# Thirty of 38 pairs of up-projection tiles by seven half-size products, with GpSimd making part of the low halves

## What was changed

`SEVEN` marks whole runs of pairs: 12 of 16 in the first feed-forward part, 9 of 11 pairs of gate and up tiles in the second, so 30 of 38 in place of 14. Of the low halves of a pair's seven weight operands, those numbered in `LOWS` are made by GpSimd, all others by VectorE as before: three in "up" and "times", five in "swish" (the gate). `cap` moves what is left of a pair's evictions to earlier places in the tiles that follow it.

```diff
-SEVEN = "----" "7-7-" "7-7-" "7-7-", "--7-" "7-7-" "7--"
+SEVEN = "----" "7777" "7777" "7777", "--77" "7777" "777"
+LOWS = {"up": (1, 3, 5), "swish": (0, 2, 3, 5, 6), "times": (1, 3, 5)}
...
-    def after_seven(self, g, hold=False):
-
-        left, self.left7, n, steps = self.left7, [], 0, list(g)
+    def after_seven(self, g, hold=False, cap=3):
+
+        left, self.left7, n, steps = [(min(at, cap), y) for at, y in self.left7], [], 0, list(g)
...
             yield from self.after_seven(self.residual("w_ff_down", "u1", range(8 * c, 8 * c + 8), "mix2" if c == 3 else None, "norm_mix_2",
-                                                      ("w_ff_up", 4096 - 128, 0)))
+                                                      ("w_ff_up", 4096 - 128, 0)), cap=1)
...
-            yield from self.after_seven(self.residual("w_down_2", "u2", range(8 * c, 8 * c + nt), "fin" if c == 2 else None, None, None))
+            yield from self.after_seven(self.residual("w_down_2", "u2", range(8 * c, 8 * c + nt), "fin" if c == 2 else None, None, None), cap=1)
...
                 order.append(("feed", (len(ops), self.lo_engine)))
+                if i in LOWS[p.ev]:
+                    self.pool_lows.add(len(ops))
                 p.ops[i] = len(ops)
...
+        for n, (kind, what) in enumerate(order):
+            if kind == "feed" and what[0] + 2 in self.pool_lows:
+                order[n] = kind, (what[0], "pool")
         return order
```

More of the change, by code:

```diff
@@ L454, in __init__ @@
         self.lo_engine = "dve"
-        self.nseven, self.left7, self.last7 = 0, [], {}
+        self.nseven, self.left7, self.last7, self.pool_lows = 0, [], {}, set()
     def paced(self, key, work, *chains):
```

## What the kernel has to compute

```python
# first block
h2 = rmsnorm(x, g_mlp_norm[l])
u = jax.nn.relu(jnp.einsum('bsd,df->bsf', h2, w_ff_up[l]))          # 1024 -> 4096
x = x + jnp.einsum('bsf,fd->bsd', u * u, w_ff_down[l])
...
# second block
gate, up = _split_cols(rmsnorm_2(x, norm_ffn[l]) @ w_gate_up[l], (D_FF_2, D_FF_2))   # 1024 -> 2 x 2816
x = x + (jax.nn.silu(gate) * up) @ w_down[l]
```

## The kernel as it stood

| | |
|---|---|
| time, median of 3 runs (lowest to highest) | 2165.33 us (2163.25 to 2165.59) |
| profiled execution: its span | 2163.6 us |
| TensorE matmul (PE) busy | 2145.8 us, 99% |
| weight loads (PEld) | 1765.8 us, 82% |
| VectorE (DVE) | 1256.1 us, 58% |
| ScalarE (ACT) | 1038.3 us, 48% |
| GpSimd (POOL) | 469.9 us, 22% |
| chain that ended last | PE 97%, DVE 1%, ACT 1%, DMA 1% |
| VectorE `wlo<-stage,whi` | 492 of them, 378.0 us, mean 787 ns |
| GpSimd `wlo<-stage,whi` | 176 of them, 239.7 us, mean 1371 ns |
| granted TensorE clock, mean | 0.998 |

### One profiled run, no edit

How to read it: one execution, slowest core, us unless ns; L and a number is a source line. 1 busy time by engine, 2 the same in 40 slices (tenths; PEclk the granted TensorE clock), 3 DMA queues, 4 the chain that set the end, 5 groups by cost and what they waited for, 6 DMA issues and landing times.

```text
span 2163.6 us, 33576 instructions
## 1 busy us (share of the span) xinstructions
PE 2145.8 (99%) x12460; PEld 1765.8 (82%) x12460; DVE 1256.1 (58%) x2298; ACT 1038.3 (48%) x1950; POOL 469.9 (22%) x372
## 2 busy tenths in 40 slices
PE   9999999999999999999999999999999999999998
PEld 7777778888888888878787887777788888888887
DVE  5535664445845546666767335665556458757464
ACT  6655653333534435456657433544435445434244
POOL 2443220001201102354555550000110001101001
PEclk9999999999999999999999999999999999999999
DMA  5223212333333323322222224222234322323332
GB/s 183 79 83 96 67 54 83 97 98 98 94 97 102 100 86 108 99 74 81 62 84 65 64 83 137 84 84 78 77 93 129 112 69 93 103 88 108 97 104 92
DMA packets 107218, 199.31 MB, mean 92 GB/s; under 512 B 11800, under 2 KB 13976, under 8 KB 106800
## 3 DMA queue, kind: packets, MB, share of 16 engines
q1 hardware_dynamic: 107056, 197.16, 29.3%
HBM read 194.97 MB, written 2.15 MB: 91 GB/s over the span
## 4 chain that ended last, share of the span: by engine, by line
PE 97%; DVE 1%; ACT 1%; DMA 1%; issue 0%; SPq 0%; DVEq 0%; ACTq 0%
PE bank L1258 25%; PE bank L1264 24%; PE bank L1260 24%; PE bank L1210 20%; PE bank L1213 3%; PE bank L1279 1%; PE bank L1282 1%; PE bank L1284 1%; DMA stage<-in_wall 0%; DMA x<-in_xT 0%; DVE fout L2277 0%; DVE acc L2277 0%; SPq L2988 0%; ACT sqb L1828 0%; ACT whi L1788 0%
## 5 line engine op out<-in xcount | busy, mean ns | idle before, releaser
L1788 ACT ACTIVATE whi<-stage 128x512 fp32r<-128x512 f32 x668 | 412.9, 625 | 383.9 <-PE bank L1264 331.1
L1258 PE MATMUL bank<-hh,whi 128*128 128x512 f32 x1456 | 585.9, 402 | 0.4 <-ACT bv L1879 0.3
L1264 PE MATMUL bank<-hh,wlo 128*128 128x512 f32 x1456 | 568.7, 391 | 0.4 <-DVE wlo L2277 0.4
L1260 PE MATMUL bank<-hl,whi 128*128 128x512 f32 x1456 | 568.1, 390 | 0.4 <-DVE hl L2280 0.3
L2277 DVE TENSOR_TENSOR wlo<-stage,whi 128x512 fp32r<-128x512 f32 x492 | 378.0, 787 | 63.9 <-ACT whi L1788 59.3
L1264 PEld LDWEIGHTS bank<-hh,wlo 128*128 128x128 f32 x1456 | 273.3, 188 | 60.1 <-DVE wlo L2277 1.5
L1258 PEld LDWEIGHTS bank<-hh,whi 128*128 128x128 f32 x1456 | 273.7, 188 | 58.1 <-issue 3.7
L1260 PEld LDWEIGHTS bank<-hl,whi 128*128 128x128 f32 x1456 | 274.0, 188 | 54.6 <-DVE hl L2280 1.7
L2867 POOL TENSOR_TENSOR wlo<-stage,whi 128x512 fp32r<-128x512 f32 x176 | 239.7, 1371 | 310.1 <-ACT whi L1788 309.7
L2277 DVE TENSOR_TENSOR x<-bank,x 128x512 f32<-128x512 f32 (+1 forms) x81 | 55.5, 685 | 170.3 <-PE bank L1264 170.2
L2867 POOL TENSOR_TENSOR acc<-acc,sqb 128x512 f32<-128x512 f32 x34 | 45.7, 1345 | 278.5 <-ACT sqb L1801 278.5
(11 more groups left out here) (448 smaller groups left out, 3987.3 us busy)
## 6 DMA issues: line engine op xcount, KB each, us to landing
stage<-in_wall SPq DMA_DIRECT2D x682, 256.0 KB, 2.7
gbc<-rows SPq DMA_DIRECT2D x8, 512.0 KB, 3.9
band<-in_toep SPq DMA_DIRECT2D x16, 256.0 KB, 3.5
x<-in_xT SPq DMA_DIRECT2D x8, 256.0 KB, 5.5
fb<-rowsf SPq DMA_DIRECT2D x8, 256.0 KB, 3.7
out_y<-fout SPq DMA_DIRECT2D x8, 256.0 KB, 2.6
memx<-in_memT SPq DMA_DIRECT2D x1, 1024.0 KB, 9.2
memx<-in_mem2T SPq DMA_DIRECT2D x1, 1024.0 KB, 4.8
```

Source lines behind the costliest of these rows:

```text
L1258: pe.matmul(o, wh, hi, start=j == 0, stop=False)
L1260: pe.matmul(o, wh, lo, start=False, stop=False)
L1264: i = pe.matmul(o, wl, hi, start=False, stop=end)
L1788: act.activation(k.whi[u % NSPLIT][:], k.source(u), ACT.Copy).then_inc(*up("whi", u))
```

## On the chip

The kernel now needs 2.8% more time.

| | before | after |
|---|---|---|
| time, median (lowest to highest), us | 2165.46 (2163.25 to 2166.04) | 2225.20 (2222.86 to 2225.65) |
| ratio to before, with 95% interval | | 1.0278 (1.0264 to 1.0293) |
| profiled execution: its span, us | 2163.6 | 2221.1 |

The change makes the kernel 60 us slower. First the page of the kernel after: busy time of the engines, the shares of the chain that ended last, and the costliest groups of low halves.

A forecast was written before the change was run, and what follows sets the result against it. TensorE was taken as the bound, gaining 13 us, but feeding by VectorE and GpSimd would outweigh it: the terms summed to +18 us, lowered to +11 us, so 2176 us, range 2155 to 2198.

The forecast's parts named there:

- what bounds, and what would replace it: TensorE bounds the kernel and would gain 13 us on sixteen more pairs; feeding by barely overlapping VectorE and GpSimd outweighs it.
- the price of a pair: VectorE and GpSimd together need about 12.1 us per "up" or "swish" pair, 13.4 per "times", against TensorE's 10.07.
- the slack: About 7 us of each run's work lies before its first product or after its last; four-pair "up" runs stay near 42 us.
- the discount: The summed loss of +18 us was lowered to +11 us for VectorE's own overlaps of PSUM reads and less blocking.
- The way to the other side: Blocking is partial or hides in buffer slack, TensorE stays the bound, most of 13 us arrives: 2154 us; faster 0.25.

## Review

### Why the prediction was right in direction and wrong in size

**The main cause.** A GpSimd operation on SBUF stops the VectorE operations that read two SBUF tiles, for as long as it runs: one that lasts 0.68 us alone took 1.80 us behind a GpSimd operation of 1.29 us. The change gives GpSimd 108 low halves in stretches where VectorE has little but such operations to do, so the two engines take turns, and TensorE waits. Moving one operand of VectorE's operations in the runs to PSUM, at equal count, order and waits, brought the time from 2224.44 us (the same instructions with that operand in SBUF) to 2177.45 us, 47.0 of the 59.7 us that the change lost. Some 5 to 7 of these 47 come and go with TensorE's clock (last section). With all low halves back on VectorE the kernel took 2185.14 us, 40.1 us less than with the change. Of what is left with the PSUM operand part is GpSimd's slowness itself: TensorE still waited 4.1 us for its low halves in the longest run. None of these kernels came down to the 2165.46 us before the change.

**Right: what bounds, and what would replace it.** The forecast said that TensorE alone would gain 0.81 us on each of 16 pairs, 13 us, and that the feeding would take this away and more, because GpSimd and VectorE hardly overlap. The second half held. The first is shown only for the first feed-forward part: with the PSUM operand a run of four "up" pairs by seven products took 40.86 us, where two such pairs and two ordinary ones had taken 41.96 us, and TensorE's own pace is 40.3 us (28 products of 1.44 us); with the change itself it took 47.62 us. In the second part TensorE never came to that pace, and no kernel measured here collected the 13 us.

**Right, in part by luck: the price of a pair.** From one blocked pair of operations before the change the forecast took 1.2 us for a GpSimd operation and 0.64 us for one of VectorE, hence 12.1 us for an "up" pair and 25.5 us for a gate and an up pair together. Below are, in the changed kernel, the third "up" pair of the first run and three such double pairs, and last a double pair of the kernel with the same instructions and the operand in SBUF (window, its length, busy time of TensorE, of its weight loads, of VectorE, ScalarE and GpSimd, the granted clock, DMA share, GB/s).

```profile
659.50:672.36 12.86, 10.85 (x86) 10.24 (x85) 12.16 (x16) 7.21 (x15) 6.77 (x5) 1.00 0.26 83
...
1977.13:2004.35 27.22, 23.44 (x171) 22.61 (x170) 23.62 (x32) 12.86 (x25) 15.98 (x10) 0.87 0.25 82
2004.35:2029.56 25.21, 21.22 (x171) 20.40 (x169) 24.05 (x30) 12.31 (x25) 16.01 (x10) 1.00 0.24 79
...
2123.11:2148.65 25.54, 21.52 (x170) 20.47 (x169) 24.38 (x31) 12.46 (x25) 15.99 (x10) 1.00 0.27 83
```

```profile
1976.62:2002.12 25.50, 21.52 (x171) 20.48 (x169) 24.34 (x31) 12.49 (x25) 15.99 (x10) 1.00 0.26 86
```

The double pairs take 25.2 to 25.5 us where the clock is 1.00, as forecast; where it fell to 0.87 one took 27.22 us. What makes up the time of a double pair was not taken apart. The "up" pair took 0.8 us more than forecast: VectorE was busy for 12.16 us and waited 0.70 us for a high half. That 12.16 is so near 12.1 is luck. The operations that the forecast had counted took 10.8 us, less than it said, and the additions that read PSUM, which it had not counted, took 1.3 us. The price of an "up" pair was thus 9 us too small over 12 pairs. The fallen clock, which the forecast did not have, added about 4 us: the runs of eight and of six pairs took 101.25 and 74.53 us, and 98.61 and 73.18 us in the kernel with the operand in SBUF, where the clock fell less.

**Wrong: the slack.** The step that failed said that about 7 us of each run's work lies before its first product or after its last, so that a run of four "up" pairs would come out near its old 42 us. Four steady pairs of 12.86 us would be 51.4 us and the run took 47.6, so 3.8 us lay outside. In the second part, at 25.5 us for a double pair and with the clock nearly full, it was 1.5, 3.4 and 3.3 us (51.0 - 49.5, 102.0 - 98.6, 76.5 - 73.2). Over six runs that is about 20 us instead of 42, so another 22 us. The trace shows how short the head start is: operands are made two to three units ahead, 3 to 4 us of TensorE's work; the first pair runs at full pace (7 products of 1.44 us), and in the second pair the fifth product already starts 2.77 us after the fourth.

**Wrong: the discount.** The sum as the terms gave it was +18 us; it was lowered to +11 for "VectorE's own overlaps of PSUM reads and less blocking". Both are there, but they were no gain on the sum: there is less blocking than counted (10.8 us of a pair instead of 12.1), and what that saves goes to the operations on PSUM that the sum left out. They do run beside GpSimd (0.41 us in the middle of one of its operations), but they take their place in VectorE's queue. That cost 7 us more.

**Left out.** The down projections behind the runs became longer: the first by 0.8 us (44.28 against 43.52), the first two of the second part by 1.3 and 1.2 us (44.82 and 44.74 against 43.52). At the start of the first TensorE waits 0.3 us, and its weight loads 1.0 us, for the low half of an activation of the last pair, which GpSimd makes. The blocking is not the reason there: with the PSUM operand the first took 45.04 us. Whether the earlier places of the leftover evictions (`cap`) have a part in it is open, since no run changes them alone. All that lies outside the runs is 4.7 us of span (57.5 - 52.8).

The terms nearly close: 9 for the price, 4 for the clock, 22 for the slack, 7 for the discount and 5 outside the runs are 47 us, against 57.5 - 11 = 46.5 us of span.

**The way to the other side** that was named, blocking that is partial or hides in the buffers' slack, is not what the trace shows: a sum that meets a GpSimd low half of 1.29 us at its start lasts 1.80 us instead of 0.68.

The Trainium skill's page "SBUF — State Buffer", section "Who interferes with whom", has the rule: the ports that VectorE and GpSimd share are an exclusive lock, a VectorE instruction with two SBUF inputs contends there with a GpSimd instruction that reads SBUF, and one with at most one SBUF input, outside the 2-port perf modes, does not contend. This case's trace agrees (1.80 us against 0.68 with two SBUF inputs; 0.41 us with a PSUM input), and the pair of runs with the operand in PSUM or in SBUF shows it in the time (2177.45 and 2224.44 us).

### What to carry to other kernels

GpSimd is no second VectorE for element-wise work on two SBUF tiles: count the two as one engine, with about 1.2 us on GpSimd against 0.6 us on VectorE for the same 128x512 subtraction, and give such work to GpSimd only where VectorE reads PSUM or idles. Count VectorE's operations on PSUM too: they overlap with GpSimd, but they stand in VectorE's queue. Before a tight run is made longer, work out the steady price of one repetition on the feeding engines, and credit the slack at its ends with no more than the look-ahead of the buffers. When the waits of the bounding engine name a helper, look at what stopped the helper's sources: here TensorE's waits named GpSimd (22.3 us) and ScalarE (16.8 us), and VectorE was what had been stopped.

### What the runs showed of the hardware that was not expected

Moving work off VectorE made VectorE busier: in a run of four "up" pairs it was busy for 43.23 us with 53 operations, and for 37.21 us with 62 when it made all low halves itself, because the time in which it is blocked counts as busy in the profile (1.80 us for a sum of 0.68).

The granted TensorE clock fell in two of the runs of the second feed-forward part. The view below is the changed kernel in steps of 4 us (columns as in the stretches above, the granted clock before the DMA share).

```profile
1980.00:1984.00 4.00, 3.96 (x30) 3.52 (x29) 4.00 (x6) 2.14 (x5) 1.88 (x2) 1.00 0.43 131
1984.00:1988.00 4.00, 1.96 (x17) 1.75 (x16) 4.00 (x6) 2.16 (x5) 3.62 (x3) 1.00 0.00 0
1988.00:1992.00 4.00, 2.31 (x15) 2.11 (x14) 3.30 (x4) 1.20 (x2) 4.00 (x3) 0.62 0.06 10
1992.00:1996.00 4.00, 4.00 (x22) 4.00 (x21) 2.77 (x4) 0.70 (x2) 2.23 (x2) 0.53 0.52 173
1996.00:2000.00 4.00, 4.00 (x35) 4.00 (x35) 2.60 (x4) 2.65 (x6) 1.45 (x1) 1.00 0.25 86
```

TensorE, until then nearly always busy, worked 1.96 of 4 us; then the clock came down towards the lower of its two levels (1.2 of 2.4 GHz, 0.53 in a step) and in a step of full work 22 matmuls started instead of 35; after that it was full again. Over the run of eight pairs the clock was 0.93, and 0.98 in the kernel whose VectorE operations were exchanged for equal ones with another operand in SBUF, where that run took 98.61 us instead of 101.25. The four executions of that kernel show the same: the one with a mean clock of 0.997 took 2218.57 us, the other three, at 0.994, 2223.63 to 2225.38 us. So 5 to 7 us of the loss go with the clock, as a second cost of the stalls; no run changes the clock alone. In the same stretches the clock stayed at 1.00 with the PSUM operand and with all low halves on VectorE.
